# Products of the high part first in each unit, a store ahead of a bias chain, and waits moved by some units

**Trace summary.** One profiled execution on the slowest core, in us unless ns is written; L12 is line 12 of the kernel. 1 busy time (PEld: TensorE's weight loads), 2 busy tenths in 40 slices (PEclk: granted clock), 3 DMA queues, 4 the chain that ended last, 5 costly groups with the idle time before them and its releaser, 6 DMA issues.

```text
span 2757.1 us, 36301 instructions
## 1 busy us (share of the span) xinstructions
PE 2701.6 (98%) x12481; PEld 2245.9 (81%) x12481; DVE 1528.9 (55%) x1866; ACT 1348.6 (49%) x1777; POOL 197.9 (7%) x282
## 2 busy tenths in 40 slices
PE   9799999999999999999999999999999999999998
PEld 7588888888888888888888887887777889888886
DVE  6344455566555555554444654446777755546754
ACT  6344455654444444444444554445455445555543
POOL 2100011100000000000000001101100000121100
PEclk9899999999999999999999999999999999999999
DMA  8766666666655555556666766666666666675564
GB/s 304 244 213 218 220 217 216 202 221 229 225 198 183 195 189 187 190 187 206 206 206 206 246 212 207 219 199 238 202 203 221 236 208 218 220 268 200 174 212 151
DMA packets 161506, 585.48 MB, mean 212 GB/s; under 512 B 18944, under 2 KB 18992, under 8 KB 160640
## 3 DMA queue, kind: packets, MB, share of 16 engines
q1 hardware_dynamic: 134208, 486.07, 53.4%
q0 software_dynamic: 27200, 98.05, 10.7%
HBM read 542.06 MB, written 43.56 MB: 212 GB/s over the span
## 4 chain that ended last, share of the span: by engine, by line
PE 90%; DVE 3%; DMA 3%; ACT 2%; issue 1%; POOL 0%; ACTq 0%; POOLq 0%; DVEq 0%; SPq 0%
PE acc L711 28%; PE acc L713 28%; PE acc L712 28%; DVE cv L2096 1%; PE turn L744 1%; DVE w_lo L1698 1%; ACT w_hi L1214 1%; DMA raw<-stream 1%; PE turn L1010 1%; DVE dec L2071 0%; DMA d_skew<-d_e 0%; DMA m_qkv<-d_mem 0%; PE ps_s L1157 0%; PE ps_s L1158 0%; ACT cv L1503 0%
## 5 line engine op out<-in xcount | busy, mean ns | idle before, releaser
L1698 DVE TENSOR_TENSOR w_lo<-raw,w_hi 128x1024 fp32r<-128x1024 f32 x919 | 1120.9, 1224 | 972.5 <-ACT w_hi L1214 965.1
L1214 ACT ACTIVATE w_hi<-raw 128x1024 fp32r<-128x1024 f32 x919 | 966.7, 1059 | 912.8 <-PE acc L713 882.7
L711 PE MATMUL acc<-w_hi,x_t_hi 128*128 128x512 f32 (+1 forms) x2400 | 954.8, 398 | 1.7 <-DVE w_lo L1698 1.7
L713 PE MATMUL acc<-w_hi,x_t_lo 128*128 128x512 f32 (+1 forms) x2400 | 935.5, 390 | 0.0
L712 PE MATMUL acc<-w_lo,x_t_hi 128*128 128x512 f32 (+1 forms) x2400 | 934.3, 389 | 0.0
L711 PEld LDWEIGHTS acc<-w_hi,x_t_hi 128*128 128x128 f32 x2400 | 452.4, 189 | 92.8 <-DVE w_lo L1698 3.2
L713 PEld LDWEIGHTS acc<-w_hi,x_t_lo 128*128 128x128 f32 x2400 | 451.7, 188 | 93.5
L712 PEld LDWEIGHTS acc<-w_lo,x_t_hi 128*128 128x128 f32 x2400 | 452.5, 189 | 90.4 <-issue 1.9
L711 PE MATMUL acc<-w_hi,ff_t_hi 128*128 128x512 f32 x352 | 137.3, 390 | 0.0
L713 PE MATMUL acc<-w_hi,ff_t_lo 128*128 128x512 f32 x352 | 137.0, 389 | 0.0
L712 PE MATMUL acc<-w_lo,ff_t_hi 128*128 128x512 f32 x352 | 136.9, 389 | 0.0
(11 more groups left out here) (390 smaller groups left out, 2646.5 us busy)
## 6 DMA issues: line engine op xcount, KB each, us to landing
raw<-stream SPq DMA_DIRECT2D x919, 512.0 KB, 4.2
d_in<-tile POOLq DMA_DIRECT2D x20, 512.0 KB, 3.6
d_ev<-tile POOLq DMA_DIRECT2D x20, 512.0 KB, 3.7
d_x<-tile POOLq DMA_DIRECT2D x16, 512.0 KB, 4.8
xin<-d_x POOLq DMA_DIRECT2D x16, 512.0 KB, 7.2
qkv<-d_in POOLq DMA_DIRECT2D x32, 192.0 KB, 3.7
xin<-x POOLq DMA_DIRECT2D x8, 512.0 KB, 7.1
gates<-d_in POOLq DMA_DIRECT2D x8, 512.0 KB, 5.7
```

The costliest lines, as they stand in the source:

```text
L711: nc.tensor.matmul(out, a_hi, w_hi[:, s, w], start=first and c == 0, stop=False)
L713: mm = nc.tensor.matmul(out, a_lo, w_hi[:, s, w], start=False, stop=last and c == UCH - 1)
L1214: nc.scalar.activation(w_hi[:, u.slot, :], raw[:, u.slot, :], ACT.Copy).then_inc(hi_ready, 1)
L1698: nc.vector.tensor_tensor(w_lo[:, s, :], raw[:, s, :], w_hi[:, s, :].bitcast(F32), ALU.subtract).then_inc(lo_ready, 1)
```

**Timings so far.**

| what | value |
|---|---|
| time, median of 3 runs | 2756.28 us (2755.48 to 2757.35) |
| the profiled execution's own time | 2758.86 us |
| its span | 2757.1 us |
| PE busy | 2701.6 us (98%) |
| DVE busy | 1528.9 us (55%) |
| ACT busy | 1348.6 us (49%) |
| POOL busy | 197.9 us (7%) |
| mean granted clock of PE | 0.993 |

**Reference program.**

```
first block:  proj = rmsnorm(x) @ w_in;  x += (sigmoid(gate_sb)*(y_sb @ w_sb_out) + sigmoid(gate_ca)*(y_ca @ w_ca_out)) @ w_mix_out
              x += (silu(g) * u) @ w_ffn_out,   g, u = split(rmsnorm(x) @ w_ffn_in)
              x += sigmoid(rmsnorm(x) @ w_ple_gate) * (p @ w_ple_in)
even layer:   proj = rms_norm(x) @ w_in0;  x += concat[short conv, ssd (4 groups), memory attention] @ w_out0
odd layer:    proj = rms_norm(x) @ w_in1;  q = rms_norm(c_q) @ w_uq;  kv = rms_norm(c_kv) @ w_ukv
              q, k of 16 heads = [128 plain columns, 64 rotated by position];  causal attention
              x += concat[attention * silu(z_c), memory attention] @ w_out1
memory:       mem_n = rms_norm(mem);  k, v = mem_n @ w_mk, mem_n @ w_mv   (both layers)
```

**Patch.** In each unit PE now waits for the high part alone, runs the eight products that read it, then waits for the low part and runs its four products. Each product still loads its own 128 x 128 block. The last four units wait for their low parts one by one. On POOL the four stores of the memory stage come ahead of the chain of transfers that builds the bias, and `norm(1)` with them. Several hooks move to later units, the same ones on all engines that take part. The 64 rotated columns of the heads are stored apart, and are loaded, rotated and transposed for two heads at once: 16 transposes where 32 were, with 4 for the key in place of 2. The gain columns are loaded by ACT's queue, and half of the final stores are issued by ACT. The warm-up products ahead of the first unit go from 6 to 4.

```diff
-AHEAD = 6
+AHEAD = 4
...
         for t in range(TH):
-            for b in (0, 2, 1, 3):
-                s_ = fin_ready if b < 2 else fin_act
-                sp.wait_ge(s_, 2 * t + b % 2 + 1)
+            for b in range(2):
+                sp.wait_ge(fin_ready, 2 * t + b + 1)
                 sp.dma_start(out_v[:, t, b * NBW:(b + 1) * NBW], res[:, b, t, :]).then_inc(fin_out, 16)
-        sp.wait_ge(fin_out, 16 * 8)
+        sp.wait_ge(fin_out, 16 * 4)
+        sp.wait_ge(act_moved, 16 * 5)
...
-        pool.dma_start(gain[:, 0:122], io["gain_cols"]).then_inc(tile_moved[0], 16)
+        pool.dma_start(posi[:, :], io["positions"]).then_inc(tile_moved[0], 16)
...
         for b in range(2):
             load_tile(x_v, At(b), b, [(squared, b + 3)])
+        for b in range(4):
+            store_tile(halves(d_mem), At(b), b % 2, sums_out, B0["mem"] + b + 3)
+            if b < 2:
+                load_tile(x_v, At(b + 2), b, [(squared, b + 5)])
+        norm(1)
         pool.dma_start(pl_row[:, :, :], halves(io["p"])).then_inc(late_in, 16)
-
         pool.wait_ge(e_built, 3)
...
         pool.memset(bias[0:CHUNK, :, CHUNK:P], NEG).then_inc(bias_ready, 1)
         pool.memset(bias[0:CHUNK, :, H3 - CHUNK:H3], NEG).then_inc(bias_ready, 1)
-        for b in range(4):
-            store_tile(halves(d_mem), At(b), b % 2, sums_out, B0["mem"] + b + 3)
-            if b < 2:
-                load_tile(x_v, At(b + 2), b, [(squared, b + 5)])
-        norm(1)
         din_v = halves(d_in)
...
+            if J % 2 == 0:
+                j = J // 2
+                if j:
+                    pool.wait_ge(at_loaded[3], AT_LOADS + 16 * j)
+                pool.dma_start(lrope[j % 2][:, :, :], q_v[:, :, 2048 + P * j:2048 + P * (j + 1)])\
+                    .then_inc(at_loaded[3], 16)
+            pool.dma_start(lq[s][:, :, :], q_v[:, :, P * J:P * (J + 1)]).then_inc(at_loaded[s], 16)
             pool.dma_start(lkv[s][:, :, :], kv_v[:, :, 256 * J:256 * (J + 1)]).then_inc(at_loaded[s], 16)
...
         def unit(u, src, chunk, bank, first, last, width=NBW):
 
 
-            pe.wait_ge(lo_ready, u.times(1, 1 + RING))
             s = u.slot
+            pe.wait_ge(hi_ready, u.times(1, 1))
             for c in range(UCH):
                 w = slice(c * width, (c + 1) * width)
                 for t in range(TH):
-                    a_hi = src[0][:, chunk + c, t * P:(t + 1) * P]
-                    a_lo = src[1][:, chunk + c, t * P:(t + 1) * P]
                     out = acc[2 * bank + t][:, 0:width]
-                    nc.tensor.matmul(out, a_hi, w_hi[:, s, w], start=first and c == 0, stop=False)
-                    nc.tensor.matmul(out, a_hi, w_lo[:, s, w], start=False, stop=False)
-                    mm = nc.tensor.matmul(out, a_lo, w_hi[:, s, w], start=False,
-                                          stop=last and c == UCH - 1)
+                    for x in range(2):
+                        nc.tensor.matmul(out, src[x][:, chunk + c, t * P:(t + 1) * P], w_hi[:, s, w],
+                                         start=first and c == 0 and x == 0, stop=False)
+            pe.wait_ge(lo_ready, u.times(1, 1 + RING))
+            for c in range(UCH):
+                w = slice(c * width, (c + 1) * width)
+                for t in range(TH):
+                    mm = nc.tensor.matmul(acc[2 * bank + t][:, 0:width], src[0][:, chunk + c, t * P:(t + 1) * P],
+                                          w_lo[:, s, w], start=False, stop=last and c == UCH - 1)
             mm.then_inc(unit_used, 1)
 
         def last_units(u, src, chunk, bank):
 
-            for n in range(SPLIT_T):
-                pe.wait_ge(lo_ready, u + n + 1 + RING)
             for t in range(TH):
                 out = acc[2 * bank + t][:, :]
                 for n in range(SPLIT_T):
+                    if t == 0:
+                        pe.wait_ge(lo_ready, u + n + 1 + RING)
...
-            pair_of("ein", 2, i, 1, 8, x3_t, 0, lambda p: mem_job(0, At(0, i, 1), p - 4))
+            pair_of("ein", 2, i, 1, 8, x3_t, 0, lambda p: mem_job(0, At(0, i, 1), p - 6))
...
         def turn_group(p, n):
 
             for h in range(2):
-                if p == 2 + 2 * h:
+                if p == (3 if n < 3 else 1) + 3 * h:
                     pe.wait_ge(s_tile, n + 1)
...
         def short(p, j):
-            if p == 6 + 7 * j:
+            if p == 8 + 7 * j:
...
-                    for t in range(TH):
-                        mm = nc.tensor.transpose(turn[1][:, t * P:(t + 1) * P], lq[J % 3][:, t, 64:192],
-                                                 ident[:, :])
-                    mm.then_inc(l_qr_ps, 1)
+                    if J % 2 == 0:
+                        for t in range(TH):
+                            mm = nc.tensor.transpose(turn[1][:, t * P:(t + 1) * P], lrope[J // 2 % 2][:, t, :],
+                                                     ident[:, :])
+                        mm.then_inc(l_qr_ps, 1)
...
+        act.dma_start(gain[:, 0:122], io["gain_cols"]).then_inc(act_moved, 16)
...
-            if (b, k) in ((2, 6), (2, 7), (3, 3), (3, 4)):
-                n = ((2, 6), (2, 7), (3, 3), (3, 4)).index((b, k))
+            if (b, k) in ((3, 0), (3, 1), (3, 5), (3, 6)):
+                n = ((3, 0), (3, 1), (3, 5), (3, 6)).index((b, k))
...
+            for b in range(2, 4):
+                act.wait_ge(fin_act, 2 * t + b - 1)
+                act.dma_start(halves(io["out"])[:, t, b * NBW:(b + 1) * NBW], res[:, b, t, :]).then_inc(act_moved, 16)
```

More of the change, by code:

```diff
@@ L213, in program @@
     ybuf, = row_of(WD, ("ybuf", [P, TH, D], F32))
-    (kr, cosn, sinn, ang, ang2, ang3, lz0, lz1, lp0, lp1, lpt0, lpt1, kr_t) = row_of(
+    (kr, cosn, sinn, ang, ang2, ang3, lz0, lz1, lp0, lp1, lpt0, lpt1) = row_of(
         WD + 73 * K, ("kr", [P, TH, 64], F32), ("cosn", [P, TH, 64], F32), ("sinn", [P, TH, 64], F32),
@@ L217, in program @@
         ("lz0", [P, H3], F32), ("lz1", [P, H3], F32), ("lp0", [P, H3], F32), ("lp1", [P, H3], F32),
-        ("lpt0", [P, H3], F32), ("lpt1", [P, H3], F32), ("kr_t", [P, TOK], F32))
+        ("lpt0", [P, H3], F32), ("lpt1", [P, H3], F32))
     lz, lp, lpt = (lz0, lz1), (lp0, lp1), (lpt0, lpt1)
-    kr_pad = place("kr_pad", [P, TH, P], F32, WD + 76 * K)
-    lq0, lq1, lkv0, lkv1, lqk0, lqk1 = row_of(
-        XT + 3 * K, ("lq0", [P, TH, 192], F32), ("lq1", [P, TH, 192], F32),
+    kr_pad = place("kr_pad", [P, TH, 192], F32, WD + 76 * K)
+    kr_t = place("kr_t", [P, 2, TOK], F32, END + 16 * K)
+    lq0, lq1, lrope0, lkv0, lkv1, lqk0, lqk1 = row_of(
+        XT + 3 * K, ("lq0", [P, TH, P], F32), ("lq1", [P, TH, P], F32), ("lrope0", [P, TH, P], F32),
         ("lkv0", [P, TH, 256], F32), ("lkv1", [P, TH, 256], F32),
         ("lqk0", [P, 2 * TOK], F32), ("lqk1", [P, 2 * TOK], F32))
-    lq2 = place("lq2", [P, TH, 192], F32, XT + 14 * K)
+    lq2 = place("lq2", [P, TH, P], F32, XT + 14 * K)
+    lrope = (lrope0, place("lrope1", [P, TH, P], F32, WD + 74 * K + 512))
     lkv2 = place("lkv2", [P, TH, 256], F32, WD + 86 * K)
@@ L229, in program @@
         WD + 60 * K, ("lr0", [P, TOK], F32), ("lr1", [P, TOK], F32),
-        ("lsm", [P, 16], F32), ("rswap", [P, TH, 64], F32))
+        ("lsm", [P, 16], F32), ("rswap", [P, TH, P], F32))
     lr = (lr0, lr1)
@@ L272, in program @@
     x_in = sem("x_in")
+    act_moved = sem("act_moved")
     turned = sem("turned")
@@ L420, in _ @@
         pool.dma_start(inv[:, :], io["inv"].partition_broadcast(P)).then_inc(small_in, 16)
-        pool.dma_start(posi[:, :], io["positions"]).then_inc(small_in, 16)
         pool.memset(tri[:, :], 1.0).then_inc(mask_ready, 1)
@@ L663, in load_latent @@
                 pool.wait_ge(l_y_ps, J)
-            pool.dma_start(lq[s][:, :, :], q_v[:, :, 192 * J:192 * (J + 1)]).then_inc(at_loaded[s], 16)
+            if J % 2 == 0:
[5 more added lines that the diff above has]
+            pool.dma_start(lq[s][:, :, :], q_v[:, :, P * J:P * (J + 1)]).then_inc(at_loaded[s], 16)
             pool.dma_start(lkv[s][:, :, :], kv_v[:, :, 256 * J:256 * (J + 1)]).then_inc(at_loaded[s], 16)
@@ L676, in _ @@
             store_block(kv_v, "ukv", b, 0, At(b), b % 2)
-            if b == 3:
+            if b == 2:
                 for s in range(2):
@@ L1104, in omem_beside @@
                 pe.wait_ge(r_kr, 1)
-                for t in range(TH):
-                    mm = nc.tensor.transpose(ps_s[:, t * P:(t + 1) * P], kr_pad[:, t, :], ident[:, :])
+                for a in range(2):
+                    at = 64 * (1 - a)
+                    for t in range(TH):
+                        mm = nc.tensor.transpose(ps_s[:, (a * TH + t) * P:(a * TH + t + 1) * P],
+                                                 kr_pad[:, t, at:at + P], ident[:, :])
                 mm.then_inc(pe_once, 1)
@@ L1135, in latent_heads @@
                     pe.wait_ge(at_loaded[J % 3], AT_LOADS + 32 * (J // 3 + 1))
-                    pe.wait_ge(l_rot, J + 1)
+                    if J % 2 == 0:
```

(77 more changed lines are left out.)

**Estimate beforehand.** PE, busy 98% of the span, was taken to bound the kernel; winning back its idle time and the slow clock behind stops summed to about 41 us, giving 2715 us, with 2701 to 2736 us in 8 cases of 10.

**Effect.** Change in run time: -1.7%.

The changed kernel takes 2709.19 us (median of 4 runs, 2706.86 to 2710.89), beside 2755.89 us for the kernel before (median of 4, 2755.48 to 2757.35). The ratio is 0.9829, with a 95% interval of 0.9812 to 0.9846: faster by 46.7 us by the medians.

The account below looks back on a forecast made before the run.

Parts of the forecast that it names:

- The long stop: PE's largest stop, 19.8 us near 75 us, rooted in a store behind the bias chain: putting the stores first gives 20 us.
- a term of 2 us: The slow clock of PE after the other stops: an estimated 2 us more to win.
- The ssd groups: Three waits, 10.2 us, lose most when their second half comes three units later instead of two: 8 us.
- The order of the unit: Order inside the unit: neutral in steady stages, since a first product behind a met wait takes 390 ns against 389.
- The way to end slower: Second wait breaks overlap of weight loads and products: 60 ns in each of 919 units, 55 us, 2770 us; slower: 0.07.
- Start and warm-up: At the start, the first product need not wait for the low part, 1.2 us; gains may land sooner, 1 us.
- The even layer's memory heads: The memory heads' loads get two more units: 2.7 us won.
- The transposes: Fourteen transposes fewer, at 0.11 us each in the chain: 1.5 us won.
- The last four units: Not all need be split before the first starts: 2.6 us, and about 1.5 us for slow products after that stop.

**Why the prediction held, and where its parts did not.**

**The main cause.** The kernel is faster mostly because four stores of the memory stage no longer stand, in GpSimd's order, behind the chain of transfers that builds the bias. Before, ScalarE stood behind one of these stores and split no weights, and TensorE stood for 19.8 us. With that reordering alone, the kernel took 2735.0 us against 2758.9, and the trace of it is 22.2 us shorter, of 49.7 us between the traces of the whole change. The second cause is the ssd groups' later places: alone they gave 2747.9 us against 2758.9, 10.6 us by the trace.

**The long stop.** The prediction took 20 us for it, from a wait of ScalarE for a store that GpSimd had not issued, and put the slow products after all stops but the last into a term of 2 us. Measured 22.4 us: 19.8 of standing, and 2.6 more because the granted clock was 0.50 for 5 us after PE resumed. Right in mechanism. Two details were misread: the stop is not near 75 us, where ScalarE's wait began, but from 83.2 to 102.9 us, and PE lacked the high part too, as the stop stayed at 19.8 us, now named after the high part, when the order of the unit alone was changed. The bias chain now runs beside the input stage, and PE is busy for all of 60 to 300 us. In its section "Engine vs sequencer instructions" the page "PSUM — Partial Sum Buffer" of the Trainium skill says that GpSimd's queue is strictly first in, first out; the trace agrees, since the store was sent only after the chain's waits of 9.6, 11.3 and 6.1 us. The kernel before, in the chain of waits (start us, us, what):

```profile
64.84 9.84 DMA d_e<-e_rows
...
74.96 11.94 DMA d_skew<-d_e
...
88.08 6.95 DMA bias<-d_skew
...
96.01 3.21 DMA d_mem<-tile
```

**The ssd groups.** The prediction took 8 us of their 10.2 us of waits. From the dt unit to the even output 12.6 us were gained. With the later places alone 10.6 us were gained between the feed-forward output and the even output, and all three waits of 3.4 us went; with the later places but the old order of a unit the stretch is 2.0 us longer than in the changed kernel. The new order cuts the waits for low parts from 3.8 to 0.4 us, but waits for other inputs take 2.5 us in their place, so it takes only 0.9 us off PE's waits; the other 1.1 us stays open. The step that failed here is the size: more of the waits went than the 8 us taken, and the slow clock after each of three stops was not in this term but in the 2 us for the other stops (after the first of them the granted clock was 0.72 between 1966 and 1970 us, and five products took 0.43 or 0.39 us).

**The order of the unit.** The prediction held it neutral in the steady stages, because a first product behind a met wait took 390 ns against 389. That row was weak ground: it is the mean of four products of each unit, of which only the first stands behind the wait. The forecast held all the same: the 400 units between the input stage and the feed-forward output moved by 0.1 us. The way to end slower, 60 ns for a second wait in each of 919 units, did not happen: with the order alone the kernel took 2757.3 us, ratio 0.9992 (0.9983 to 1.0002) to the kernel before. What the prediction did not treat is the order beside the moved waits: taking it out of the changed kernel lengthens the trace by 5.6 us. That is read from one trace of each. By the times, the ratios to the kernel before are 0.9840 and 0.9829 and their intervals overlap, so that the order is worth more there than alone is not shown. The order has no stop of its own to remove in the kernel before: the one long wait there was named after a low part, but ACT had not made the high part either.

**Start and warm-up.** The prediction took 2.2 us at the start (1.2 for the low part, 1 for the gains); measured 1.8, of which the order alone gives 1.1. It did not see that the start holds together: with four warm-up products and the old order the first low part came 2.3 us too late and slow products followed up to 15.2 us. That the two warm-up products fewer are what makes it so is argued from this trace, not shown by a run.

**The even layer's memory heads.** 2.7 us were forecast, and from the feed-forward output to the dt unit 4.9 were gained. Before, PE waited there 2.8 us for a load, and in the changed kernel it waits for nothing between 1500 and 1880 us; the slow products behind the stop were not in the term (granted clock 0.59 between 1668 and 1672 us). This was read from the two traces only.

**The short convolution.** The prediction has no term for it, though the change moves its places too. PE waited 1.7 us ahead of its transposes before and does not any more, and from the even output to the latents 1.9 us were gained, again by the two traces only.

**The transposes.** 1.5 us were forecast for fourteen fewer, and from the latents to the odd output 1.7 were gained. That is not the term by itself: a wait of 1.0 us ahead of a head's transposes went as well, and waits for loads of the memory heads grew from 0.2 to 1.6 us. The change also issues the first heads' loads one block earlier, in a line that the diff above leaves out. No run tried the transposes alone.

**The last four units.** 4.1 us were forecast (2.6 of waiting, 1.5 of slow products), and from the first product of the odd output to the last one of the first token half the stretch fell from 109.9 to 105.6 us, 4.3. The granted clock there was 0.57 for 4 us before, and 1.00 after. The two traces are all there is for this too.

**The end.** Nothing was forecast for the half of the final stores that ScalarE now issues, and nothing came: from the end of the first token half's last product to the end of the span it was 14.05 us and is 14.09. The chain of waits shows 4.38 us of "issue" in it, before and after. This is no cost of issuing: GpSimd idles until the second token half has been multiplied, added and summed, as its row in the kernel before says (start us, us, what, idle before):

```profile
2750.42 0.93 POOL L694 TENSOR_TENSOR rstd<-mean,expo 128x1 f32<-128x1 f32 x1 [4.41 <-DVE mean L2441]
```

**The sum.** 41 us were forecast, 46.7 measured by the medians and 49.7 by the traces. What is short is mostly the clock: one lump of 2 us stood for the slow products behind all stops but the last, where the long stop alone had 2.6. The short convolution's 1.9 us had no term, and the ssd waits went whole.

**What to carry to other kernels.**

Read a long wait back to the engine that issues the transfer, not to the one that waits: the wait here was named after a low part on VectorE, and its root was a store behind an unrelated chain on GpSimd. Price a stop of TensorE as the standing time plus the slow products that may follow it. An order that lets work begin on half of its input shows nothing where inputs are early, so try it also beside the change that makes them late, and repeat the times until they settle it.

**What the runs showed of the hardware that was not expected.**

- A second wait between products, already met, showed no cost: the 400 units between the input stage and the feed-forward output moved by 0.1 us in all, at about 227 ns from one product to the next.
- Just after the start the record of the granted clock and the products do not agree. In the changed kernel with the old order of the unit, this stretch is recorded at 1.00 while the chain shows 0.43 us for each of its products:

```profile
9.00:15.00 6.00, 6.00 (x14) 4.72 (x15) 5.03 (x11) 4.61 (x7) 0.00 (x0) 1.00 1.02 416
```

- The same stop did not always bring slow products. The last four units waited 2.6 us for a low part in the kernel before, and the granted clock was 0.57 from 2736 to 2740 us behind it. With only the ssd places moved they waited 2.6 us too, and the products behind ran at the full clock:

```profile
2726.00:2730.00 4.00, 3.78 (x17) 3.14 (x18) 0.08 (x1) 0.00 (x0) 0.00 (x0) 1.00 0.00 0
```
